# A layer norm on one engine, the start of the next stage in a new order, and constant products in two gaps

## The chip, the cores and the metric

The kernel runs on the eight cores of one Trainium2 chip. The cores don't speak to each other: each computes 64 of the 512 prompt positions from beginning to end, with a short halo of earlier positions. The metric is the device time in microseconds of the slowest core. Cores 0 to 3 are one die, cores 4 to 7 the other.

## The reference

The computation is one step of a two-layer decoder. Layer 0 is a mixer of gated linear attention and retention, layer 1 a gated short convolution. After each of the two follows a layer norm, then a gated feed-forward with a causal convolution of width 3, then another layer norm:

```python
for layer in range(DEPTH):          # DEPTH = 2
    h = mixer(x)  or  short_conv(x)
    x = layer_norm(ALPHA * x + h, ln1_g[layer], ln1_b[layer])
    h = conv_ffn(x)                 # u = x @ w_in; conv; silu(g) * a; @ w_out
    x = layer_norm(ALPHA * x + h, ln2_g[layer], ln2_b[layer])

def layer_norm(x, g, b):
    mu, var = mean(x), mean((x - mu) ** 2)
    return (x - mu) * rsqrt(var + eps) * g + b
```

So there are four norms over 1024 features. The first three each stand between two stages; the fourth gives the output.

## The kernel before

A core holds 72 rows (`NT`: 64 own positions, 6 of halo, 2 of decoding). All weights come in 100 units of 1 MB (128 partitions by 8 tiles by 256 columns, or 2 tiles by 1024), which SyncE loads into a ring of 6, later 9 buffers. Every float32 product is made of three products of the faster float32r type: ScalarE copies a unit to a high part (`w_hi`, line 898), VectorE subtracts it and leaves a low part (`w_lo` or `late_lo`, line 1099), and TensorE (lines 592 to 594) adds up high x by high w, low x by high w and high x by low w. TensorE waits for a unit with `wait_split(e, n)`, which is a count of low parts made; VectorE makes these one after the other in the order of the units, where its program says `split_to(limit)` (units below the limit).

The order of each engine's work is written out by hand, and each engine works its list in order; semaphores tie them together.

A norm goes so. TensorE has added the stage's output up in two banks (`ACCUM`). VectorE (`norm`, lines 1340 to 1375) first splits the first unit of the next stage (`split_to(last_unit + 2)`), then adds x, takes the statistics by halves of 512 features, and makes the normed rows `x_tok`, half by half (lines 1357 to 1365). ScalarE makes the root and centres the second half (`xn`, line 1020); GpSimd multiplies that half by the gain (`gain_half`, lines 565 to 569); VectorE's last step for it scales and adds the bias. TensorE turns `x_tok` by eight transposes (`norm_turn`, line 815), ScalarE copies four of them at a time to `x_hi` (line 1026), VectorE subtracts for `x_lo` (line 1372). After the first norm VectorE then makes twelve updates of the retention state (`ret_inc`, line 1304); after each of the first three it splits four more units (`split_to(last_unit + AHEAD - 1)`).

The next stage begins on TensorE with `rows_of(..., first=True)` (lines 819 to 832): for each of two units, after `wait_split`, eight feature tiles with three products each, 24 products a unit; in the first unit each half of the tiles waits for its `x_ready`, which counts `x_lo`. Both units write to one bank. After them ScalarE copies the rows out (`copy_rows`, line 1034), TensorE turns them back (line 841), and ScalarE and VectorE make the convolution and the gate.

GpSimd otherwise loads the next norm's gain and bias rows (`load_rows`) and stores state to memory.

Of the kernel before, what the change touches and what calls it, by code (L numbers as in the profile page):

```python
# [27 lines left out]
P = 128  # L28
# [215 lines left out]
def build(nc, x_slots, x_rows, w_low, w_units, gate_up, vecs_in, tabs_in, masks_in, gla_in, ret_in, ln_rows, ret_rows, gla_row,  # L244
# [4 lines left out]
    def sem(name):  # L249
        if name not in made:  # L250
            made[name] = ctx.enter_context(nc.semaphore(name))
        return made[name]
# [18 lines left out]
    with ctx:  # L271
# [124 lines left out]

        ACCUM, ROWS, TURNED, NORMED = (2, 0), (1, 3), (4, 5), (6, 7)
        rows_done, rows_copied, turned = sem("rows_done"), sem("rows_copied"), sem("turned")
        h_ready, out_done, x_ready = sem("h_ready"), sem("out_done"), sem("x_ready")
        H_FIRST = {"mix": 0, 0: N_MIXOUT, "sc": N_MIXOUT + NQ, 1: N_MIXOUT + NQ + N_GROUPS}  # L400
        GROUP = {0: 0, "sc": NQ, 1: NQ + N_GROUPS}
# [60 lines left out]
        def wait_split(e, n):  # L462

            e.wait_ge(lo_made, n + 1)
# [46 lines left out]
        @block.gpsimd  # L511
        def _(e):
            e.memset(a_lr[:, :], 1.0).then_inc(sem("a_cleared"), 1)
            e.dma_start(up[:, :], gate_up).then_inc(sem("up_loaded"), 16)
            e.memset(la_win[:, :, :], 0.0)
            e.memset(k_g[:, :, :], 0.0)
            e.memset(q_g[:, :, :], 0.0)
            e.memset(dk[:, :, :], 0.0)
            e.memset(sc_g[:, :, :], 0.0)
            e.memset(q_gd[:, :, :, :], 0.0)  # L520
            e.memset(q_rd[:, :, :, :], 0.0)
            e.memset(k_t[:, :, :, :], 0.0)
            e.memset(q_t[:, :, :, :], 0.0).then_inc(sem("cleared"), 1)

            e.wait_ge(sem("la_pre_made"), 1)
            e.wait_ge(sem("tabs_loaded"), 16)
            e.tensor_scalar(gate_t[:, LAST - 1, :], la_pre[:, LAST, :], tab("is_rest"), None, ALU.mult).then_inc(sem("later_summed"), 1)
            e.tensor_tensor(gate_t[:, LAST, :], la_pre[:, 0, :], la_pre[:, 1, :], ALU.add)
            for c in range(LAST - 2, -1, -1):
                e.wait_ge(sem("later_summed"), LAST - 1 - c)  # L530
                e.tensor_tensor(gate_t[:, c, :], gate_t[:, c + 1, :], la_pre[:, c + 1, :], ALU.add).then_inc(sem("later_summed"), 1)
            e.tensor_tensor(gate_t[:, LAST, :], gate_t[:, LAST, :], la_pre[:, 2, :], ALU.add).then_inc(sem("later_summed"), 1)

            e.wait_ge(sem("vecs_loaded"), 16)
            o, n = VEC["ffn_past0"][0], DEPTH * 2 * NU * NSAMP
            m = 2 * KD * NSAMP
            e.dma_start(past_out[:, 0:n], vecs[:, o:o + n]).then_inc(sem("stored"), 16)
            e.dma_start(past_out[:, n:n + m], vec("sc_past", 0, m)).then_inc(sem("stored"), 16)

            e.wait_ge(sem("state_added"), 2 * NC)  # L540
            for j in range(2):
                e.dma_start(ret_g[:, j, :], ret_rows[j].partition_broadcast(NT)).then_inc(sem("ret_rows_loaded"), 16)

            e.wait_ge(sem("gla_row_loaded"), 16)
            for j in range(2):
                wait_piece(e, "win", "r_g", j)
            e.tensor_tensor(z_r["r_g"][:, :, :], z_r["r_g"][:, :, :], bc(gla_g[:, :], 1, GH), ALU.mult).then_inc(sem("gla_gained"), 1)
            e.wait_ge(sem("ret_rows_loaded"), 32)
            for j in range(2):
                wait_piece(e, "win", "g_r", j)  # L550
            for j in range(2):
                e.tensor_tensor(ret_g[:, j, :], ret_g[:, j, :], z_r["g_r"][:, :, :].rearrange("p h v -> p (h v)"), ALU.mult).then_inc(sem("ret_gained"), 1)
            e.wait_ge(sem("f_g_made"), 1)
            e.dma_start(gla_new, f_g[:, :, :, :]).then_inc(sem("stored"), 16)
            def load_rows(n):
                if n:
                    e.wait_ge(sem("x_tok_made"), 2 * n)
                e.dma_start(rows[:, 0, :], ln_rows[n, 0].partition_broadcast(NT)).then_inc(sem("rows_loaded"), 16)
                e.dma_start(rows[:, 1, :], ln_rows[n, 1].partition_broadcast(NT)).then_inc(sem("rows_loaded"), 16)


            e.wait_ge(piece_done, len(pieces))
            load_rows(0)

            def gain_half(n):

                e.wait_ge(sem("half_centred"), n + 1)
                e.wait_ge(sem("rows_loaded"), 32 * (n + 1))
                e.tensor_tensor(xn[:, HALF:D], xn[:, HALF:D], rows[:, 0, HALF:D], ALU.mult).then_inc(sem("half_gained"), 1)

            gain_half(0)
            e.wait_ge(sem("f_r_made"), NV)
            e.dma_start(ret_new, f_r[:, :, :, :]).then_inc(sem("stored"), 16)
            load_rows(1)
            gain_half(1)
            e.wait_ge(sem("last_made0"), NQ)
            e.dma_start(last0, last[0][:, :, :]).then_inc(sem("stored"), 16)
            load_rows(2)
            gain_half(2)
            e.wait_ge(sem("lastc_made"), N_GROUPS)  # L580
            e.dma_start(last_c, lastc[:, :, :]).then_inc(sem("stored"), 16)
            load_rows(3)
            e.wait_ge(sem("last_made1"), NQ)
            e.dma_start(last1, last[1][:, :, :]).then_inc(sem("stored"), 16)
            gain_half(N_NORMS - 1)
            e.wait_ge(sem("stored"), 7 * 16)

        @block.tensor
        def _(e):
# [189 lines left out]
            def project(un, hi, lo, kk, n_k, norm):  # L779
# [9 lines left out]
                if kk + 2 < n_k:  # L789
                    mm.then_inc(unit_used, 1)  # L790

            def mix_out(i):

                if i == 0:
                    for n in range(len(pieces) - PROJ, len(pieces)):
                        if n % PROJ in ACCUM:
                            e.wait_ge(piece_free[n % PROJ], n // PROJ + 1)
                e.wait_ge(h_ready, i + 1)
                project(U_MIXOUT + i, hm_hi, hm_lo, 2 * i, KD, 0)
# [19 lines left out]
            def rows_of(un, r, units, norm, first):  # L819

                if r >= 2:
                    e.wait_ge(rows_copied, r - 1)
                elif r:
                    e.wait_ge(sem("f_r_made"), NV)
                for s in range(units):
                    wait_split(e, un + s)
                    wh, wl = parts(un + s, KD)
                    for k in range(KD):
                        if first and s == 0 and k % 4 == 0:
                            e.wait_ge(x_ready, 2 * norm + k // 4 + 1)  # L830
                        mm = products(ps[0:NT, ROWS[r % 2], s * UC:(s + 1) * UC], x_hi[:, k, :], x_lo[:, k, :], wh[:, k, :], wl[:, k, :], k == 0, k == KD - 1)
                    mm.then_inc(rows_done if s == units - 1 else unit_used, 1)

# [23 lines left out]

            norm_turn(0)
            ffn(0, 0)
            norm_turn(1)  # L860
            un = U_SC
            for j in range(N_GROUPS + SC_LAG):
# [9 lines left out]
                if j >= SC_LAG:  # L872
                    e.wait_ge(h_ready, H_FIRST["sc"] + j - SC_LAG + 1)
                    project(un, h_hi, h_lo, 2 * (j - SC_LAG), KD, 2)
                    un += 1
            norm_turn(2)
            ffn(1, 2)

        @block.scalar
        def _(e):  # L880
# [134 lines left out]
            def norm(n, last_unit):  # L1015
                split_to(last_unit + AHEAD - 3)
                e.wait_ge(sem("ln_var"), n + 1)
                e.activation(rstd[:, 0:1], ln_mean[:, 1:2], ACT.Sqrt, bias=eps[0:NT, :]).then_inc(sem("ln_root"), 1)

                e.activation(xn[:, HALF:D], xn[:, HALF:D], ACT.Identity, bias=ln_mean[:, 0:1], scale=-1.0).then_inc(sem("half_centred"), 1)  # L1020
                if n == N_NORMS - 1:
                    return
                for half in range(2):
# [58 lines left out]
        def _(e):  # L1082
# [257 lines left out]
            def norm(n, last_unit):  # L1340
# [12 lines left out]
                e.wait_ge(sem("ln_var"), n + 1)  # L1353
                e.wait_ge(sem("rows_loaded"), 32 * (n + 1))

                s = slice(0, HALF)
                link(e.scalar_tensor_tensor(xn[:, s], xn[:, s], ln_mean[:, 0:1], rows[:, 0, s], ALU.subtract, ALU.mult))  # L1357
                e.wait_ge(sem("ln_root"), n + 1)
                link(e.reciprocal(rstd[:, 0:1], rstd[:, 0:1]))
                e.scalar_tensor_tensor(x_tok[:, s], xn[:, s], rstd[:, 0:1], rows[:, 1, s], ALU.mult, ALU.add).then_inc(sem("x_tok_made"), 1)  # L1360

                s = slice(HALF, D)
                link(e.tensor_scalar(rstd[:, 1:2], rstd[:, 0:1], -1.0, None, ALU.mult))
                e.wait_ge(sem("half_gained"), n + 1)
                e.scalar_tensor_tensor(x_tok[:, s], xn[:, s], rstd[:, 1:2], rows[:, 1, s], ALU.mult, ALU.add).then_inc(sem("x_tok_made"), 1)
                if n == N_NORMS - 1:
                    return
                for half in range(2):
# [227 lines left out]
```

## Time and profile before

| | us |
|---|---|
| median of 3 runs | 482.47 (482.44 to 484.4) |
| the profiled execution | 482.22 |
| span of its slowest core (core 1) | 480.2 |
| median span, cores 0 to 3 | 479.8, mean clock 0.860 |
| median span, cores 4 to 7 | 476.0, mean clock 0.902 |
| core 1 busy: TensorE, VectorE, ScalarE, GpSimd | 436.6, 376.6, 278.5, 36.9 |

The profiled execution's own time is 2.0 us over the span of its slowest core. A busy time says nothing on its own: what bounds a stage is read from the stretch. The granted clock of TensorE is given as a share of 2.4 GHz; 0.50 is its lower level, 1.2 GHz. A float32 product of TensorE leaves two records in the trace, a float32r product one. Starts of TensorE's records follow one another faster than a record is long, since products overlap.

### The profile page before, as it was taken

The numbers are of one execution on the slowest core, as the hardware profiler recorded it, in microseconds if no ns is written. First come the engines' busy times: TensorE is split into PE (matmuls) and PEld (weight loads), VectorE is DVE, ScalarE is ACT, GpSimd is POOL, SyncE is SP. The second block draws the span as 40 slices with busy tenths as digits, with TensorE's granted clock in tenths as the row PEclk, the third lists the DMA queues.
The fourth block names the chain that finished last, engine by engine and source line by source line (L and its number), as shares of the span: only waits on it lengthen the run. The fifth ranks groups of instructions, "written<-read, shape, count | busy, mean of one in ns | idle before, by whom it ended". The sixth has DMA issues, their size and how long they took to land. (4 is left out here: it accounts for less than half of the span.)

```text
span 480.2 us, 7563 instructions; the slowest of 8 cores (475.2 to 480.2 us)
## 1 busy us (share of the span) xinstructions
PE 436.6 (91%) x2994; PEld 383.9 (80%) x2994; DVE 376.6 (78%) x661; ACT 278.5 (58%) x346; POOL 36.9 (8%) x44
## 2 busy tenths in 40 slices
PE   1998878999999997999999996999968999999993
PEld 0698768998899956998888873998938988888861
DVE  2576969722391169999999998879899999999985
ACT  3594501222382164897868885487454996788851
POOL 3024000000152002000000001000001000000001
PEclk9989879999799998988888887688887888888887
DMA  8999302222473299999999999599994999999200
GB/s 223 300 320 337 117 4 85 89 89 94 119 251 121 89 306 350 283 333 344 344 347 342 347 336 316 170 317 313 324 297 154 330 316 344 323 327 321 98 10 23
DMA packets 17573, 114.69 MB, mean 239 GB/s; under 512 B 2173, under 2 KB 2437, under 8 KB 4738
## 3 DMA queue, kind: packets, MB, share of 16 engines
q1 hardware_dynamic: 16162, 109.94, 69.3%
q0 software_dynamic: 1376, 4.26, 2.8%
q8 instruction: 24, 0.39, 0.3%
q14 instruction: 11, 0.09, 0.1%
HBM read 112.35 MB, written 1.84 MB: 238 GB/s over the span
## 5 line engine op out<-in xcount | busy, mean ns | idle before, releaser
L1099 DVE TENSOR_TENSOR w_lo<-w_raw,w_hi 128x2048 fp32r<-128x2048 f32 x58 | 131.8, 2303 | 30.3 <-ACT w_hi L898 30.3
L898 ACT ACTIVATE w_hi<-w_raw 128x2048 fp32r<-128x2048 f32 x58 | 108.6, 1912 | 1.9 <-DMA w_raw<-w_units 1.9
L592 PE MATMUL ps<-w_hi,x_hi 128*72 128x256 f32 x320 | 97.3, 304 | 1.2 <-DVE w_lo L1099 0.8
L593 PE MATMUL ps<-w_hi,x_lo 128*72 128x256 f32 x320 | 96.8, 303 | 0.0
L594 PE MATMUL ps<-w_lo,x_hi 128*72 128x256 f32 x312 | 94.8, 304 | 0.0
L592 PE MATMUL ps<-w_hi,xp_hi 128*128 128x256 f32 (+1 forms) x280 | 85.0, 303 | 1.1 <-DVE xp_lo L1114 0.7
L593 PE MATMUL ps<-w_hi,xp_lo 128*128 128x256 f32 (+1 forms) x280 | 82.1, 293 | 0.0
L594 PE MATMUL ps<-w_lo,xp_hi 128*128 128x256 f32 (+1 forms) x280 | 82.0, 293 | 0.0
L592 PEld LDWEIGHTS ps<-w_hi,xp_hi 128*128 128x128 f32 (+1 forms) x280 | 53.7, 192 | 4.7 <-issue 2.0
L593 PEld LDWEIGHTS ps<-w_hi,xp_lo 128*128 128x128 f32 (+1 forms) x280 | 53.8, 192 | 0.1
L592 PEld LDWEIGHTS ps<-w_hi,x_hi 128*72 128x72 f32 x320 | 51.5, 161 | 2.9 <-DVE w_lo L1099 1.0
L594 PEld LDWEIGHTS ps<-w_lo,xp_hi 128*128 128x128 f32 (+1 forms) x280 | 53.8, 192 | 0.0
L593 PEld LDWEIGHTS ps<-w_hi,x_lo 128*72 128x72 f32 x320 | 51.7, 162 | 1.1
L594 PEld LDWEIGHTS ps<-w_lo,x_hi 128*72 128x72 f32 x312 | 50.6, 162 | 0.0
L1034 ACT ACTIVATE u_tok<-ps,tabs 72x512 f32<-72x512 f32 (+1 forms) x30 | 19.6, 654 | 52.6 <-PE ps L594 52.6
L1099 DVE TENSOR_TENSOR late_lo<-late_raw,w_hi 128x2048 fp32r<-128x2048 f32 x19 | 42.8, 2286 | 4.2 <-ACT w_hi L898 4.2
L594 PE MATMUL ps<-late_lo,x_hi 128*72 128x256 f32 x136 | 41.4, 304 | 0.0
L592 PE MATMUL ps<-late_hi,x_hi 128*72 128x256 f32 x128 | 39.6, 309 | 0.2 <-DVE x_lo L1372 0.2
L593 PE MATMUL ps<-late_hi,x_lo 128*72 128x256 f32 x128 | 39.4, 308 | 0.0
L592 PE MATMUL ps<-w_hi,h_hi 128*72 128x512 f32 x80 | 35.4, 443 | 0.6 <-DVE h_lo L1414 0.6
L898 ACT ACTIVATE w_hi<-late_raw 128x2048 fp32r<-128x2048 f32 x19 | 35.6, 1914 | 0.0
L593 PE MATMUL ps<-w_hi,h_lo 128*72 128x512 f32 x80 | 34.7, 433 | 0.0
(239 smaller groups left out, 706.2 us busy)
## 6 DMA issues: line engine op xcount, KB each, us to landing
w_raw<-w_units SPq DMA_DIRECT2D x73, 1024.0 KB, 7.7
late_raw<-w_units SPq DMA_DIRECT2D x27, 1024.0 KB, 7.6
rows<-ln_rows POOLq DMA_DIRECT2D x8, 288.0 KB, 7.4
xp_raw<-x_slots SPq DMA_DIRECT2D x4, 512.0 KB, 8.2
tabs<-tabs_in SPq DMA_DIRECT2D x1, 817.0 KB, 18.9
ret_new<-f_r POOLq DMA_DIRECT2D x1, 768.0 KB, 9.1
ss_r<-ret_in SPq DMA_DIRECT2D x1, 512.0 KB, 26.8
vecs<-vecs_in SPq DMA_DIRECT2D x1, 384.0 KB, 25.2
```

What stands on the lines that cost most here:

```text
L592: e.matmul(out, hi, wh, start=start, stop=False)
L593: e.matmul(out, lo, wh, start=False, stop=False)
L594: return e.matmul(out, hi, wl, start=False, stop=stop)
L898: e.activation(lead_of(n), raw(n), ACT.Copy).then_inc(hi_made, 1)
L1034: e.activation(u_tok[:, r % 4, 0:tiles * P], ps[0:NT, ROWS[r % 2], 0:tiles * P], ACT.Copy, scale=tab("is_token", NT)).then_inc(rows_copied, 1)
L1099: e.tensor_tensor(low(n), raw(n), lead_of(n).bitcast(F32), ALU.subtract).then_inc(lo_made, 1)
```

## The change

Three edits. In the norm, ScalarE's centring and GpSimd's gain of the second half go; VectorE does for both halves the two steps that it did for the first. TensorE issues six float32 products of constants into a bank not in use, after the first feed-forward and after the short convolution, ahead of `norm_turn`. And `rows_of` of a stage's first two units waits for both units at once and then goes by halves of the features: for each half, once `x_hi` is made, high by high and high by low products of both units, then, once `x_lo` is made, low by high.

```diff
+        WARM, WARM_BANK = 6, 4
...
-            def gain_half(n):
-                e.wait_ge(sem("half_centred"), n + 1)
-                e.wait_ge(sem("rows_loaded"), 32 * (n + 1))
-                e.tensor_tensor(xn[:, HALF:D], xn[:, HALF:D], rows[:, 0, HALF:D], ALU.mult).then_inc(sem("half_gained"), 1)
...
+            def keep_warm():
+                for i in range(WARM):
+                    e.matmul(ps[0:NT, WARM_BANK, 0:2 * P], ident[:, 0:NT], tabs[:, 0:2 * P], start=True, stop=True, skip_group_check=True)
...
+                if first:
+                    wait_split(e, un + 1)
+                    for half in range(2):
+                        e.wait_ge(sem("x_hi_made"), 2 * norm + half + 1)
+                        for s in range(units):
+                            wh, wl = parts(un + s, KD)
+                            out = ps[0:NT, ROWS[r % 2], s * UC:(s + 1) * UC]
+                            for k in range(4 * half, 4 * half + 4):
+                                e.matmul(out, x_hi[:, k, :], wh[:, k, :], start=k == 0 and s == 0, stop=False, skip_group_check=True)
+                                e.matmul(out, x_hi[:, k, :], wl[:, k, :], start=False, stop=False, skip_group_check=True)
+                        e.wait_ge(x_ready, 2 * norm + half + 1)
+                        for s in range(units):
+                            wh, wl = parts(un + s, KD)
+                            out = ps[0:NT, ROWS[r % 2], s * UC:(s + 1) * UC]
+                            for k in range(4 * half, 4 * half + 4):
+                                mm = e.matmul(out, x_lo[:, k, :], wh[:, k, :], start=False, stop=k == KD - 1, skip_group_check=True)
+                            if half:
+                                mm.then_inc(rows_done if s == units - 1 else unit_used, 1)
+                    return
...
             ffn(0, 0)
+            keep_warm()
             norm_turn(1)
...
+            keep_warm()
             norm_turn(2)
...
-                e.activation(xn[:, HALF:D], xn[:, HALF:D], ACT.Identity, bias=ln_mean[:, 0:1], scale=-1.0).then_inc(sem("half_centred"), 1)
...
-                s = slice(HALF, D)
-                link(e.tensor_scalar(rstd[:, 1:2], rstd[:, 0:1], -1.0, None, ALU.mult))
-                e.wait_ge(sem("half_gained"), n + 1)
-                e.scalar_tensor_tensor(x_tok[:, s], xn[:, s], rstd[:, 1:2], rows[:, 1, s], ALU.mult, ALU.add).then_inc(sem("x_tok_made"), 1)
+                for i in range(2):
+                    s = slice(i * HALF, (i + 1) * HALF)
+                    link(e.scalar_tensor_tensor(xn[:, s], xn[:, s], ln_mean[:, 0:1], rows[:, 0, s], ALU.subtract, ALU.mult))
+                    if i == 0:
+                        e.wait_ge(sem("ln_root"), n + 1)
+                        link(e.reciprocal(rstd[:, 0:1], rstd[:, 0:1]))
+                    e.scalar_tensor_tensor(x_tok[:, s], xn[:, s], rstd[:, 0:1], rows[:, 1, s], ALU.mult, ALU.add).then_inc(sem("x_tok_made"), 1)
```

The two `split_to` calls of VectorE's `norm` stay as they are.

## Rows read from the trace of the kernel before

**Rows 1.** Busy time by stretch, core 1: stretch, length, engines, clock, DMA share, GB/s

```profile
220.00:240.00 20.00, 20.00 (x134) 17.57 (x133) 19.51 (x31) 15.01 (x20) 0.00 (x0) 0.81 0.99 341
```

**Rows 2.** The same stretch, core 6 (PE, PEld, DVE, ACT, POOL, clock, DMA, GB/s)

```profile
220.00:240.00 20.00, 19.70 (x148) 17.33 (x147) 19.79 (x37) 17.50 (x22) 0.00 (x0) 1.00 1.00 347
```

**Rows 3.** Timeline of VectorE, second norm: start us, us, engine, line, operation

```profile
297.19 0.75 DVE L1357 SCALAR_TENSOR_TENSOR xn<-xn,ln_mean,rows 72x512 f32<-72x512 f32 x1 [0.25 <-DVE ln_mean L1352]
...
298.16 1.60 DVE L1360 SCALAR_TENSOR_TENSOR x_tok<-xn,rstd,rows 72x512 f32<-72x512 f32 x1
...
299.86 0.75 DVE L1365 SCALAR_TENSOR_TENSOR x_tok<-xn,rstd,rows 72x512 f32<-72x512 f32 x1
...
301.89 0.46 DVE L1372 TENSOR_TENSOR x_lo<-ps,x_hi 128x288 fp32r<-128x288 f32 x1 [0.39 <-ACT x_hi L1026]
302.26 2.28 DVE L1099 TENSOR_TENSOR w_lo<-w_raw,late_hi 128x2048 fp32r<-128x2048 f32 x1
```

**Rows 4.** Timeline of TensorE, second norm and the next stage's start

```profile
294.82 0.43 PE L594 MATMUL ps<-w_lo,h_hi 128*72 128x512 f32 x1
299.82 1.59 PE L815 MATMUL ps<-tabs,x_tok 72*128 72x72 f32 x8 [4.57 <-DVE x_tok L1360]
301.64 0.46 PE L592 MATMUL ps<-late_hi,x_hi 128*72 128x256 f32 x1 [0.24 <-DVE x_lo L1372]
...
305.95 0.31 PE L594 MATMUL ps<-w_lo,x_hi 128*72 128x256 f32 x1
...
309.63 0.30 PE L592 MATMUL ps<-w_hi,x_hi 128*72 128x256 f32 x1
```

**Rows 5.** Busy time by half microseconds, core 1, first and second norm (granted clock: third last)

```profile
186.50:187.00 0.50, 0.50 (x5) 0.50 (x4) 0.50 (x4) 0.50 (x1) 0.00 (x0) 0.50 0.97 295
...
189.50:190.00 0.50, 0.50 (x5) 0.50 (x4) 0.50 (x1) 0.08 (x1) 0.44 (x2) 0.59 1.16 426
...
299.50:300.00 0.50, 0.18 (x2) 0.18 (x3) 0.47 (x3) 0.00 (x0) 0.26 (x1) 0.50 0.89 344
...
306.00:306.50 0.50, 0.50 (x6) 0.50 (x5) 0.50 (x1) 0.00 (x0) 0.00 (x0) 0.81 0.00 0
```

**Rows 6.** Timeline of GpSimd, second norm

```profile
297.96 1.25 POOL L569 TENSOR_TENSOR xn<-xn,rows 72x512 f32<-72x512 f32 x1 [106.99 <-ACT xn L1020]
```

**Rows 7.** Line 1360 in all norms: duration in ns, least, median, most

```profile
L1360 DVE SCALAR_TENSOR_TENSOR x_tok<-xn,rstd,rows x4: 1599/1816/1817, 182.4 to 474.8; 72x512 f32<-72x512 f32 x4
```

**Rows 8.** Timeline of TensorE, float32 products in the first mixer

```profile
41.20 0.59 PE L648 MATMUL ps<-gate_t,ones 128*128 128x256 f32 x2
41.63 0.59 PE L647 MATMUL ps<-la_pre,tabs 128*128 128x256 f32 x2
```

**Rows 9.** Line 647: records of its four calls, durations in ns

```profile
L647 PE MATMUL ps<-la_pre,tabs x8: 379/379/454, 40.7 to 43.6; 128*128 128x256 f32 x8
```

**Rows 10.** Timeline of VectorE behind the third norm

```profile
363.83 8.89 DVE L1099 TENSOR_TENSOR w_lo<-w_raw,w_hi 128x2048 fp32r<-128x2048 f32 x4
```

**Rows 11.** Timeline of TensorE, third norm and the next stage's start

```profile
361.39 1.59 PE L815 MATMUL ps<-tabs,x_tok 72*128 72x72 f32 x8 [4.57 <-DVE x_tok L1360]
363.21 0.46 PE L592 MATMUL ps<-w_hi,x_hi 128*72 128x256 f32 x1 [0.24 <-DVE x_lo L1372]
...
370.75 0.28 PE L592 MATMUL ps<-w_hi,x_hi 128*72 128x256 f32 x1
```

**Rows 12.** Timeline of VectorE behind the first norm

```profile
187.18 1.67 DVE L1304 SCALAR_TENSOR_TENSOR f_r<-ss_r,ps 128x128 f32<-128x128 f32 x8
188.76 2.28 DVE L1099 TENSOR_TENSOR w_lo<-w_raw,w_hi 128x2048 fp32r<-128x2048 f32 x1
```

**Rows 13.** Timeline of TensorE, first norm and the next stage's start

```profile
185.07 0.47 PE L815 MATMUL ps<-tabs,x_tok 72*128 72x72 f32 x4 [0.38 <-DVE x_tok L1365]
...
191.10 0.34 PE L592 MATMUL ps<-w_hi,x_hi 128*72 128x256 f32 x1 [0.77 <-DVE w_lo L1099]
...
193.98 0.28 PE L592 MATMUL ps<-w_hi,x_hi 128*72 128x256 f32 x1
```

More of the change, by code:

```diff
@@ L563, in _ @@
             load_rows(0)
-            def gain_half(n):
-                e.wait_ge(sem("half_centred"), n + 1)
-                e.wait_ge(sem("rows_loaded"), 32 * (n + 1))
-                e.tensor_tensor(xn[:, HALF:D], xn[:, HALF:D], rows[:, 0, HALF:D], ALU.mult).then_inc(sem("half_gained"), 1)
-            gain_half(0)
             e.wait_ge(sem("f_r_made"), NV)
@@ L574, in _ @@
             load_rows(1)
-            gain_half(1)
             e.wait_ge(sem("last_made0"), NQ)
@@ L578, in _ @@
             load_rows(2)
-            gain_half(2)
             e.wait_ge(sem("lastc_made"), N_GROUPS)
@@ L584, in _ @@
             e.dma_start(last1, last[1][:, :, :]).then_inc(sem("stored"), 16)
-            gain_half(N_NORMS - 1)
             e.wait_ge(sem("stored"), 7 * 16)
@@ L828, in rows_of @@
                     for k in range(KD):
-                        if first and s == 0 and k % 4 == 0:
-                            e.wait_ge(x_ready, 2 * norm + k // 4 + 1)
                         mm = products(ps[0:NT, ROWS[r % 2], s * UC:(s + 1) * UC], x_hi[:, k, :], x_lo[:, k, :], wh[:, k, :], wl[:, k, :], k == 0, k == KD - 1)
@@ L1354, in norm @@
                 e.wait_ge(sem("rows_loaded"), 32 * (n + 1))
[L1356 to L1360, printed above, removed]
-                s = slice(HALF, D)
-                link(e.tensor_scalar(rstd[:, 1:2], rstd[:, 0:1], -1.0, None, ALU.mult))
-                e.wait_ge(sem("half_gained"), n + 1)
-                e.scalar_tensor_tensor(x_tok[:, s], xn[:, s], rstd[:, 1:2], rows[:, 1, s], ALU.mult, ALU.add).then_inc(sem("x_tok_made"), 1)
+                for i in range(2):
[5 more added lines that the diff above has]
+                    e.scalar_tensor_tensor(x_tok[:, s], xn[:, s], rstd[:, 0:1], rows[:, 1, s], ALU.mult, ALU.add).then_inc(sem("x_tok_made"), 1)
                 if n == N_NORMS - 1:
```

## The prediction

> **What bounds the kernel now.** I read the view by stretches first, core by core. In the inner part of the feed-forward stage the slowest core (core 1) has TensorE busy for all of 20 us, VectorE for 19.51, at a granted clock of 0.81 [rows 1]. On a core of the other die the same stretch has a clock of 1.00, and there VectorE fills the time with 19.79 of 20 us [rows 2]. So on core 1, which sets the time, TensorE sets the pace between norms, with VectorE close behind; a delay of TensorE's start in a stage is passed on to its end.
>
> Next the timelines of VectorE and TensorE around the second norm (after the first feed-forward). The reader sees there [rows 3, 4]: TensorE's last projection product starts at 294.82; VectorE's last steps of the norm; eight transposes from 299.82; and at 301.64 the first product of the next stage. In between VectorE makes the low parts of the new x, the second half starting at 301.89, and only behind these, from 302.26 to 304.54, the low part (w_lo) of weight unit un+1, the second of the next stage. (The first, un, was split ahead of the norm by the call `split_to(last_unit + 2)`, whose limit is un+1 and not included.) The 48 products of un and un+1 end where the next unit begins, at 309.63: 20 of them up to 305.95 at 0.2155 us each, 28 after that at 0.131. The step is the clock: 0.50 (the lower level, 1.2 GHz) at 299.5, after TensorE had done nothing for 4.57 us, and 0.81 at 306.0 [rows 4, 5].
>
> **The change part by part, against the profiled execution's 482.22 us.**
>
> *Norm on VectorE.* The first half's final step took 1.60 to 1.82 us, while GpSimd's 1.25 us multiplication ran beside it [rows 3, 6, 7]; the same operation on the second half, without GpSimd, took 0.75 [rows 3]. GpSimd's step goes, so I take 0.75 (bounds 0.75 and 1.82). VectorE then does three such steps where it had one long one, a 0.14 us step and one of 0.75: start to start 0.77 each, so 2.3 us from 298.16 to the end, 300.5, against 300.6 before (299.86 + 0.75). Gain at the second norm 0.14; at the others, where the long step is 1.82, about 0.4. The first half is ready 0.85 to 1.07 earlier. ScalarE loses a centring step that lay in a gap in which it waits for the transposes: nothing. GpSimd's queue loses a wait; its row loads behind it wait for x_tok anyway and are needed a stage later: nothing. The last norm has no stage after it and keeps its 0.4: **-0.4**.
>
> *Constant products.* Six float32 products of 256 columns, in the second and third norm's gap. Line 647 ran four such calls and left eight records, and two records take 0.43 us at clock 1.0 (41.20 to 41.63) [rows 8, 9]. So one call is 0.43, or 0.53 at 0.81, six are 3.2: from about 295.1 to 298.3. The first transposes can start at 298.95 (298.16 + 0.75), so they are not held up: cost nothing. If the price were twice that (stationary operand of another shape), TensorE would come to the transposes at 301.5, 2.5 us late, and x_lo, the split behind it and the start would be about 2 us later in two norms: the upper bound is +4, the lower one nothing.
>
> *The new start of the stage.* This is the term that decides. `rows_of` now waits first for `wait_split(e, un + 1)`, that is for the low parts of both units, and only then begins with x_hi of the first half. But the diff leaves VectorE's order as it is: x_lo of both halves, in the first norm twelve state updates, and then the split of un+1. What queues behind the waiting TensorE is everything in its program order: the products, the transposes of the next groups, the projections; for the products wait ScalarE's copy of the rows, and for that the next conversions. So TensorE starts not at x_hi of the first half but after VectorE's 2.28 us split:
> - second norm: 304.54 less the 0.14 gained = 304.4, start 304.45, against 301.64 [rows 3, 4];
> - third norm: the splits begin at 363.83, the first takes 2.28, less 0.4: start 365.8, against 363.21 [rows 10, 11];
> - first norm: eight of the state updates from 187.18, split from 188.76 to 191.04; TensorE already waited 0.77 us for it before its 25th product, at 191.10 [rows 12, 13]. Less 0.4 the start is 190.7, but with 48 products still to do, of which 24 had been done by then.
>
> The length of the 48 products hangs on the clock. Before, they took 7.99 us (second norm) and 7.54 (third, 363.21 to 370.75). At the full clock of the stretch all the way they would take 48 x 0.131 = 6.3, and in the other two 48 x 0.117 = 5.6 (24 products from 191.10 to 193.98, the first one a little longer). Now look at what the wait does: from the last transpose (about 301.3, 362.6 and 185.2) TensorE has nothing to do for 3.1, 3.2 and 5.5 us. The clock fell to 0.50 at 186.5 in the first norm too, soon after eight transposes and the first products, and rose within 189.5 to 190.0: 3.4 us low [rows 5]. So the constant products keep the engine occupied before the transposes, and the clock falls behind them. I take the low level to cost the first 3.4 us of each stage, the shortest of the three stretches seen (the others: 4.3 in the second norm; in the third 4.2, since 7.54 is 1.92 over 48 x 0.117, and 1.92 / (0.2155 - 0.117) = 19.5 products): 16 products at 0.2155, 32 at the faster rate: 7.6 us in the second norm, 7.2 in the other two.
> - first: 190.7 + 7.2 = 197.9, against 193.98: **+3.9**
> - second: 304.45 + 7.6 = 312.05, against 309.63: **+2.4**
> - third: 365.8 + 7.2 = 373.0, against 370.75: **+2.2**
>
> Bounds: with no low level +2.3, +1.1 and +0.7; with it twice as long (32 products low) +5.5, +3.8 and +3.8.
>
> *Order of the products.* The same 48, each with its own weight load; in the rows three products follow at one pace, whichever operand they load. Nothing. The high parts first were to hide the making of x_lo, but the wait for un+1 ends after x_lo is made. Unit un's buffer is freed only near the end of the 48, later than after its 24: its reload waits with TensorE, no extra.
>
> Sum: 3.9 + 2.4 + 2.2 - 0.4 = 8.1 us. Profiled execution 482.22 + 8.1 = 490.3; the median of the runs is 0.25 higher, so **490.5**.
>
> A sentence from the Trainium skill beside this ("TensorE: Matmul & The Clock Gate", "Loop structure matters more than you think"): matmuls that follow one another keep the clock up, and a long wait between them lets it drop; for the constant products alone that would mean the full clock at the start of the two later stages, which is the second rival below. The same page ("Part 4: PE-mode transpose") says that transposes don't count as activity in the same way; the fall at 186.5 just behind transposes agrees with that [rows 5], and by this rule the low level stays in all three norms.
>
> **The rivals.**
>
> *The second unit's low part is there in time (faster).* If VectorE had split un+1 before x_lo, the start would hang on x_hi and the transposes: about 301.3 and 362.65, at the full clock, 307.6 and 368.3, that is -2.0 and -2.5; the first norm and the last would give -0.4 each: 5.3 us less, 477. It decides from the point where un+1's low part is made no later than x_hi of the second half. Against it: the first split behind x_lo stands at 302.26 and in the first norm TensorE waits for just this one [rows 3, 13]. This is also the case in which the change does what its words say. Chance 0.04.
>
> *The constant products hold the clock up (slower, but by less).* Then the low level costs nothing in any norm: 2.3 + 1.1 + 0.7 - 0.4 = 3.7, 486. For it: they fill 3.2 of the 4.57 us of quiet. Against: the first norm has none, and the new quiet lies behind them. Chance 0.14.
>
> *VectorE's slack takes the delay in.* If core 1's die keeps the clock of the other, VectorE is the pace of the first feed-forward [rows 2], and up to all of the 3.9 us there is hidden: 4.2 left, 486.5. Against: TensorE's 20.00 of 20 at 0.81 [rows 1]. Chance 0.12.
>
> *The constant products are dearer than I think*, +4 as above: 494.5. Chance 0.06.
>
> The forecast has 0.64. Within 0.5% (2.4 us, about what a measurement of this kernel can tell from no change) the time comes only where the second and third rival meet (3.7 - 2.3 = +1.4): 0.03. Faster 0.04, slower 0.93. The range reaches from both milder rivals, 486, to a low level twice as long in most norms, 494.5 (all three: 495).
>
> **What would show it.** In the profile after: the first product of each stage released by VectorE's w_lo and not by x_lo, some 3.1 us (second norm) and 5.5 (first) after the last transpose; the final steps on VectorE all near 0.75; twelve records of the constant products, over before the transposes; the granted clock at 0.50 when the 48 products begin. The prediction is wrong if the first products follow x_hi within half a microsecond, or if the stage's end does not move with its start.

## The result, and the profile after

The changed kernel is slower: 489.21 us, median of five executions (489.11 to 504.57), against 482.44 for the kernel before in the same five rounds (481.65 to 484.4). The ratio is 1.0146, 95% interval 1.0097 to 1.0195. Executions in which a whole die was disturbed are left out of the ratios in this document. The profiled execution took 489.81 us; its slowest core is core 7.

Each core of the profiled execution, with its span and the mean granted clock of TensorE:

```profile
core 0: 485.8 us, clock 0.885
core 1: 486.7 us, clock 0.888
core 2: 478.9 us, clock 0.940
core 3: 481.6 us, clock 0.936
core 4: 480.1 us, clock 0.936
core 5: 476.3 us, clock 0.943
core 6: 486.0 us, clock 0.894
core 7: 488.0 us, clock 0.890
```

Two cores of each die had a lower clock than the other two. Before, the four cores of die 0 had 0.858 to 0.861 and those of die 1 about 0.90.

VectorE behind the first norm on core 7 (start, us, engine, line, operation, idle time before it and what ended that); it answers to [rows 12]:

```profile
187.16 0.46 DVE L1383 TENSOR_TENSOR x_lo<-ps,x_hi 128x288 fp32r<-128x288 f32 x1 [0.64 <-ACT x_hi L1039]
188.32 1.66 DVE L1317 SCALAR_TENSOR_TENSOR f_r<-ss_r,ps 128x128 f32<-128x128 f32 x8
189.91 2.28 DVE L1112 TENSOR_TENSOR w_lo<-w_raw,w_hi 128x2048 fp32r<-128x2048 f32 x1
```

TensorE on core 7, first norm; it answers to [rows 13]:

```profile
186.21 0.47 PE L811 MATMUL ps<-tabs,x_tok 72*128 72x72 f32 x4 [0.98 <-DVE x_tok L1375]
192.24 0.49 PE L829 MATMUL ps<-w_hi,x_hi 128*72 128x256 f32 x1 [5.56 <-DVE w_lo L1112]
...
195.73 1.91 PE L836 MATMUL ps<-w_hi,x_lo 128*72 128x256 f32 x8
197.43 0.41 PE L829 MATMUL ps<-w_hi,x_hi 128*72 128x256 f32 x1
...
200.49 0.28 PE L583 MATMUL ps<-w_hi,x_hi 128*72 128x256 f32 x1
```

The same engine around the second norm, to be held against [rows 4]:

```profile
298.89 3.32 PE L786 MATMUL ps<-tabs 128*72 128x256 f32 x12
302.56 0.52 PE L811 MATMUL ps<-tabs,x_tok 72*128 72x72 f32 x4 [0.35 <-DVE x_tok L1375]
304.01 0.52 PE L811 MATMUL ps<-tabs,x_tok 72*128 72x72 f32 x4 [0.93 <-DVE x_tok L1375]
307.77 0.46 PE L829 MATMUL ps<-late_hi,x_hi 128*72 128x256 f32 x1 [3.24 <-issue]
```

And in the third:

```profile
371.08 0.46 PE L829 MATMUL ps<-w_hi,x_hi 128*72 128x256 f32 x1 [3.24 <-issue]
...
374.54 1.57 PE L836 MATMUL ps<-w_hi,x_lo 128*72 128x256 f32 x8
375.94 0.30 PE L829 MATMUL ps<-w_hi,x_hi 128*72 128x256 f32 x1
```

Two things are to be seen. Ahead of the first product of a stage TensorE now stands still: 5.56 us for w_lo in the first norm, 3.24 in the second and third (there "issue" stands where the releaser should; in the second, VectorE's split of un+1 ran from 305.38 to 307.66 just before). And the 48 products that follow begin at the lower level. In the stretches of core 7 (length, TensorE, weight loads, VectorE, ScalarE, GpSimd, granted clock, DMA share, GB/s) the clock is 0.50 as they begin, and in the first norm it is still 0.55 five microseconds later:

```profile
192.50:193.00 0.50, 0.50 (x4) 0.50 (x4) 0.50 (x1) 0.00 (x0) 0.00 (x0) 0.50 1.02 430
197.50:198.00 0.50, 0.50 (x4) 0.50 (x3) 0.50 (x1) 0.00 (x0) 0.00 (x0) 0.55 0.70 156
220.00:240.00 20.00, 20.00 (x149) 17.49 (x148) 19.79 (x36) 17.23 (x27) 0.00 (x0) 1.00 0.99 336
...
308.00:308.50 0.50, 0.50 (x4) 0.50 (x4) 0.50 (x1) 0.50 (x1) 0.00 (x0) 0.50 0.24 57
311.00:311.50 0.50, 0.50 (x6) 0.50 (x5) 0.50 (x1) 0.00 (x0) 0.00 (x0) 0.81 0.00 0
```

To see where the time went, I took three marks from each norm: VectorE's mean (`ln_mean`), ScalarE's first copy of the rows of the next stage, and the next norm's mean. Slowest core before (core 1) against slowest core after (core 7), us:

| | before | after | difference |
|---|---|---|---|
| start to the first mean | 181.14 | 182.75 | +1.6 (ahead of every edit) |
| first mean to first copy | 13.04 | 17.94 | +4.9 |
| from there to the second mean | 102.55 | 99.85 | -2.7 |
| second mean to first copy | 13.11 | 14.85 | +1.7 |
| from there to the third mean | 48.46 | 48.47 | 0 |
| third mean to first copy | 12.65 | 15.44 | +2.8 |
| from there to the fourth mean | 102.66 | 102.77 | +0.1 |
| fourth mean to the end | 6.6 | 5.93 | -0.7 |

The sum, +7.8, is the difference of the spans (488.0 less 480.2). The three new starts cost 9.4 us. Most of the -2.7 is no gain of the edits: in the inner part of the first feed-forward core 7 had a clock of 1.00 (above), where core 1 had had 0.81 [rows 1]. Within the kernel before's own execution core 6, which had 1.00 there [rows 2], needed 100.47 us for the same distance, 2.1 less than core 1.

### The profile page after: what moved, and what is told of

It is laid out like the page before. It is cut to its first block and busy times, and to the rows that moved or that the text cites. A ratio compares the mean times of both kernels' runs of the same rounds, so it can differ in the third digit from the quotient of the medians.

```text
span 488.0 us, 7595 instructions; the slowest of 8 cores (476.3 to 488.0 us)
## 1 busy us (share of the span) xinstructions
PE 431.7 (88%) x3018; PEld 378.4 (78%) x3018; DVE 373.4 (77%) x661; ACT 276.2 (57%) x342; POOL 31.7 (6%) x40
## 5 line engine op out<-in xcount | busy, mean ns | idle before, releaser
L583 PE MATMUL ps<-w_hi,x_hi 128*72 128x256 f32 x288 | 84.5, 293 | 0.0
L584 PE MATMUL ps<-w_hi,x_lo 128*72 128x256 f32 x288 | 84.2, 292 | 0.0
L585 PE MATMUL ps<-w_lo,x_hi 128*72 128x256 f32 x272 | 79.6, 293 | 0.0
L584 PEld LDWEIGHTS ps<-w_hi,x_lo 128*72 128x72 f32 x288 | 44.1, 153 | 1.0
L583 PEld LDWEIGHTS ps<-w_hi,x_hi 128*72 128x72 f32 x288 | 44.0, 153 | 1.1
L585 PEld LDWEIGHTS ps<-w_lo,x_hi 128*72 128x72 f32 x272 | 41.6, 153 | 0.0
L1112 DVE TENSOR_TENSOR w_lo<-w_raw,late_hi 128x2048 fp32r<-128x2048 f32 x14 | 31.7, 2284 | 8.7 <-ACT late_hi L913 8.7
L585 PE MATMUL ps<-late_lo,x_hi 128*72 128x256 f32 x128 | 37.2, 291 | 0.0
L584 PE MATMUL ps<-w_hi,h_lo 128*72 128x512 f32 x80 | 33.6, 420 | 0.0
L583 PE MATMUL ps<-late_hi,x_hi 128*72 128x256 f32 x112 | 32.7, 292 | 0.0
## 6 DMA issues: line engine op xcount, KB each, us to landing
w_raw<-w_units SPq DMA_DIRECT2D x73, 1024.0 KB, 10.2
```

Of the source, the lines that this page charges most:

```text
L583: e.matmul(out, hi, wh, start=start, stop=False)
L584: e.matmul(out, lo, wh, start=False, stop=False)
L585: return e.matmul(out, hi, wl, start=False, stop=stop)
L1112: e.tensor_tensor(low(n), raw(n), lead_of(n).bitcast(F32), ALU.subtract).then_inc(lo_made, 1)
```

## The experiments

Theory A is the prediction's: the loss is the wait for the second unit's low part, which VectorE makes too late, and the low clock that follows. The rivals put it on the other edits (norm steps, constants) or on the new order of the products. The twelve kernels ran in three groups of four, each group on one chip with the kernel before beside it: median 474.15 us there in the first group, 473.92 in the second, 479.81 in the third. In the third only two of 29 executions of the kernel before, 474.11 and 474.49 us, had a mean clock over 0.93 on every core; in the others some cores had about 0.9 or less. So ratios hold within a group, in the third only with the clocks beside them, and between groups I compare stages.

The stages first, since most verdicts rest on them. Medians over the cores of each profiled execution whose mean clock was over 0.93 (at 0.81 TensorE sets another pace): the three distances between means, and in the last column the first copy after each mean, us. "Before" and "after" are the executions of the second group.

| kernel | distances | sum | first copy |
|---|---|---|---|
| before | 113.6, 60.3, 110.7 | 284.6 | 13.1, 13.0, 12.0 |
| after | 117.6, 60.7, 114.0 | 292.3 | 17.9, 14.6, 14.8 |
| before + new start alone | 117.8, 63.6, 114.0 | 295.3 | 18.2, 16.2, 15.3 |
| before + wait alone | 117.3, 63.5, 114.0 | 294.8 | 17.9, 16.2, 15.3 |
| after, old start | 112.1, 56.3, 110.5 | 278.9 | 12.6, 10.2, 11.3 |
| after, unit by unit | 112.3, 56.3, 110.4 | 279.0 | 12.6, 10.2, 11.1 |
| the same, in the third group | 112.8, 56.3, 110.4 | 279.6 | 13.3, 10.2, 11.1 |
| the same without constants (4 cores) | 114.0, 57.2, 110.7 | 281.9 | 13.8, 11.1, 11.5 |
| after, split ahead of x_lo | 112.4, 60.1, 112.5 | 285.0 | 13.4, 13.1, 13.4 |
| before + norm steps | 112.1, 59.5, 110.7 | 282.3 | 12.6, 12.1, 11.5 |
| before + constants | 112.5, 59.3, 110.5 | 282.3 | 13.05, 12.0, 11.8 |

A distance moves by about 1 us with no edit behind it. The constants alone change nothing ahead of the second mean, and still have 112.5 where the kernel before has 113.6; two of that kernel's own cores have 112.5 and 112.8. The place in the second distance is seen near the end of the short convolution: TensorE waits 2.2 us for VectorE, and the last products then run at 0.50 on core 0 (first two lines) and at 1.00 on core 1 of the same execution (last two):

```profile
345.98 0.55 PE L592 MATMUL ps<-late_hi,h_hi 128*72 128x512 f32 x1 [2.18 <-DVE h_lo L1414]
348.00:348.50 0.50, 0.50 (x3) 0.27 (x2) 0.12 (x1) 0.00 (x0) 0.00 (x0) 0.50 1.13 344
...
348.04 0.45 PE L592 MATMUL ps<-late_hi,h_hi 128*72 128x512 f32 x1 [2.17 <-DVE h_lo L1414]
349.00:349.50 0.50, 0.50 (x4) 0.29 (x3) 0.50 (x1) 0.00 (x0) 0.00 (x0) 1.00 0.89 311
```

From the first copy to the third mean it is 47.3 us on core 0 and 46.1 on core 1. So the first copies carry the argument, and a distance counts only where it moves by clearly more than 1 us.

**One part undone, one part alone.** The changed kernel with the old `rows_of`; norm steps and constants stay:

```diff
-                if first:
-                    wait_split(e, un + 1)
...
+                        if first and s == 0 and k % 4 == 0:
+                            e.wait_ge(x_ready, 2 * norm + k // 4 + 1)
```

> The changed kernel with the old start of the stage (each unit waits for its own low part, three products per tile in the old order); the norm on VectorE and the constant products stay. Theory A (the wait for the second unit's low part is the whole loss): first copy of rows some 13.0 us after the first norm's mean as before (17.9 in the changed kernel), a little earlier by the 0.4 us that the norm gains, time 480 to 482 us. Theory B (the norm on VectorE or the constant products cost time too, for example by keeping the die's clock at 0.81): above 483 us.

Measured: 474.70 us, ratio 0.9947 (0.9909 to 0.9985). The whole loss goes, and a little more. The absolute time expected was for a chip on which the kernel before takes 482; the ratio is what is to be compared. The first copy after the first mean came at 12.6 us, as theory A says. Then the other way round, the kernel before with the new `rows_of` alone (the `+` lines of the third edit):

> The kernel before with only the new start of the stage. Theory A: the whole loss is here, and without the norm's 0.4 us a norm and without the constant products it is a little larger than the changed kernel's: 489 to 491 us; first copies about 18.3, 15.2 and 15.9 us after the means. Theory B: less than half of the loss, under 486 us.

Measured: 488.15 us, ratio 1.0273 (1.0240 to 1.0305). The start alone makes the whole loss and more than the three edits together.

**The same loss on a chip at the full clock.** Before and after once more, unchanged:

> The kernel before once more, on the chip of this call, for its stages: at a granted clock of 1.00 in all stages the first copies of rows should come some 13.2 us after each mean and the first feed-forward's norms should lie 113.6 us apart, as on the undisturbed die of the first profile; about 474 us.

> The changed kernel once more, on the chip of this call. Theory A (the wait for the second unit's low part): the loss stands in the starts of the stages whatever the clock is, first copies 18.0, 14.6 and 14.8 us after the means; where the kernel before takes 474 us, 482 to 486 us, ratio about 1.02. Theory D (the difference seen first was mostly that of the clock granted to a die in the single runs): ratio under 1.01.

Measured: 473.11 in one execution, and 485.04 us, ratio 1.0242 (1.0217 to 1.0266). Here the cores of the kernel before had mean clocks of 0.945 to 0.953, and the loss is 11.1 us instead of 6.8. On the slowest core of after (core 3) the distances add up to 295.4, against 284.0 on the slowest of before (core 7): 11.4. But core 3 is one of two cores on which the clock stayed at 0.50 longer behind the second norm (first copy at 16.05 us, 14.6 at the median). By the medians of the table the loss is 7.7 us (292.3 less 284.6); in the first comparison it is 7.9 between cores 6 of the two kernels, both at 1.00 in the first feed-forward (299.4 less 291.5). So at the same clock the change costs some 8 us. Of what separates 6.8 from 11.1, 2.1 us are the first feed-forward that the kernel before spent at 0.81 on the core that sets the time; the rest is not taken apart here. The expectation for the kernel before missed in its third norm: 12.0 us instead of 13.2.

**The wait or the order.** The kernel before, its products in the old order, with nothing added but the wait:

```diff
+                if first:
+                    wait_split(e, un + 1)
```

> The kernel before with one wait added: TensorE waits for the low part of the second unit ahead of the first unit's products, whose order stays as it was. Theory A: the time of the kernel with the new start alone (488 us where the kernel before takes 474), within 1 us. Theory C (the order of products costs): clearly less, 480 us or under.

Measured: 487.84 us, ratio 1.0289 (1.0271 to 1.0306), within the interval of the kernel with the whole new start. The wait is the loss; behind it the order of the products costs nothing that can be measured, and brings nothing. Core 7 of this kernel at the second norm, VectorE and TensorE:

```profile
306.18 2.28 DVE L1101 TENSOR_TENSOR w_lo<-w_raw,late_hi 128x2048 fp32r<-128x2048 f32 x1
308.56 0.46 PE L592 MATMUL ps<-late_hi,x_hi 128*72 128x256 f32 x1 [3.24 <-DVE w_lo L1101]
```

It is the 3.24 us of the changed kernel to the digit, and here the releaser is named. In the kernel before on this chip the same product waits for x_lo, and only 0.24:

```profile
298.83 0.46 PE L592 MATMUL ps<-late_hi,x_hi 128*72 128x256 f32 x1 [0.24 <-DVE x_lo L1372]
```

**Two cures.** First, the changed kernel with the second unit split ahead of x_lo (VectorE's `norm`, behind the last x_tok):

```diff
+                split_to(last_unit + 3)
```

> The changed kernel with one call moved: VectorE makes the low part of the second unit before x_lo (behind x_tok) and not after it and the state updates. Theory A: TensorE starts when that split ends, some 2.3 us after x_tok, so about 4.0 us earlier in the first norm and 1.5 us earlier in the two others; about 484 us, if the first feed-forward is bound by VectorE it gains less, 486. Theory C (the order of the products costs by itself, by bank or weight loads, whenever it starts): still 488 us or more.

Measured: 476.96 us, ratio 1.0041 (1.0005 to 1.0076). Most of the loss is gone, but the 2.28 us on VectorE have only moved: x_lo now lies behind them. Core 7, first norm, VectorE and TensorE:

```profile
185.65 2.28 DVE L1112 TENSOR_TENSOR w_lo<-w_raw,w_hi 128x2048 fp32r<-128x2048 f32 x1
187.85 0.81 DVE L1384 TENSOR_TENSOR x_lo<-ps,x_hi 128x288 fp32r<-128x288 f32 x2
187.98 0.49 PE L829 MATMUL ps<-w_hi,x_hi 128*72 128x256 f32 x1 [1.73 <-DVE w_lo L1112]
```

Second, the changed kernel going unit by unit: it waits for un alone, does its 16 products with x_hi by halves, then its 8 with x_lo, and takes un+1 in the old way behind it:

```diff
-                    wait_split(e, un + 1)
+                    wait_split(e, un)
...
-                for s in range(units):
+                for s in range(int(first), units):
```

> The changed kernel with the high parts first, but of the first unit alone: TensorE waits for the first unit only, makes its 16 products with x_hi, then its 8 with x_lo, and only then waits for the second unit. Theory A: TensorE starts right behind the transposes, first copy about 12.5 us after the mean in all norms, 479 to 482 us. Theory C: the order costs, 485 us or more.

Measured: 474.25 us, ratio 0.9939 (0.9903 to 0.9976). High parts first without the wait. Its stages are those of the old start with the other two edits, to 0.2 us, and so is its time where every core had a mean clock over 0.93 (470.5 against 470.2 us, five executions each, with 474.0 before): here too the order brings nothing of its own. TensorE on core 7 at the second norm, and then the stretches there:

```profile
294.34 2.75 PE L786 MATMUL ps<-tabs 128*72 128x256 f32 x12
298.00 0.47 PE L811 MATMUL ps<-tabs,x_tok 72*128 72x72 f32 x4 [0.91 <-DVE x_tok L1370]
299.45 0.47 PE L811 MATMUL ps<-tabs,x_tok 72*128 72x72 f32 x4 [0.98 <-DVE x_tok L1370]
...
303.11 0.34 PE L583 MATMUL ps<-late_hi,x_hi 128*72 128x256 f32 x1 [0.38 <-DVE w_lo L1107]
```

```profile
300.00:300.50 0.50, 0.50 (x7) 0.50 (x6) 0.10 (x1) 0.50 (x2) 0.50 (x2) 1.00 1.19 377
303.00:303.50 0.50, 0.39 (x3) 0.39 (x4) 0.50 (x2) 0.50 (x1) 0.00 (x0) 1.00 0.88 287
```

Products follow the second four transposes at once and go on at 300, with the clock at 1.00. Unit un+1, the one that the changed kernel waited for at the start, now makes TensorE wait 0.38 us in the middle.

In the first norm un+1's split still comes late, 2.74 us; on core 3 the clock falls in this wait, and there and on core 4 the first copy comes at 13.8 us instead of 12.6. So I put it ahead of the state updates as well, in the unit-by-unit kernel:

> The kernel that starts with the high parts of the first unit alone, and with the second unit's split moved ahead of the twelve state updates in the first norm. Theory A: in the first norm TensorE finds the second unit ready 2.4 us earlier, first copy 10.2 to 11 us after the mean instead of 12.6, as in the other two; where VectorE is the pace of the first feed-forward (clock 1.00) the end of it moves by less than 1 us, where TensorE is (0.81) by some 1.5 to 2. In time 0 to 2 us under the kernel without that move (ratio to the kernel before 0.990 to 0.994). Theory E (VectorE's order in the first norm doesn't matter, since something else is late): first copy still at 12.5.

Measured: 472.72 us, ratio 0.9965 (0.9934 to 0.9995). The first copy came at 11.1 us instead of 12.6 (10.2 to 11 were expected), but the distance of the means stayed 112.3, though a single distance is no finer than 1 us: the head start is lost again before the next norm. In that feed-forward at a clock of 1.00 VectorE is busy throughout (19.79 of 20 us in the stretch of after shown above), which fits, though this run doesn't show that it is the reason.

**What the two good edits bring, apart.** The kernel before with the norm steps alone, with the constants alone, and the unit-by-unit kernel without and with the constants:

> The kernel before with only the norm's steps on VectorE. Forecast from the first profile: x_tok is done 0.14 to 0.4 us earlier in each of four norms, 0.4 at the end; about 1 to 1.5 us less in all (ratio 0.997 to 0.998). Rival: the first half's earlier transposes take the quiet before the stage in two and the clock is granted otherwise; then up to 3 us less (0.994) or nothing (1.000).

> The kernel before with only the constant products in the second and third norm's gap. If they hold the clock up where no new wait stands behind them: first copies 1.2 to 1.7 us earlier after the second and third mean (11.3 to 11.7 where the kernel before has 12 to 13), about 2 to 3 us less (ratio 0.994 to 0.996). If the clock falls behind them all the same: first copies as before, ratio 1.000.

> The kernel that starts with the high parts of the first unit alone, without the constant products. If the products are what keeps the clock at 1.00 over the second norm: the clock falls to 0.50 there, first copies some 1.5 us later (11.7 against 10.2), 2 to 3 us more than with them. If not: the same time as with them.

> The kernel that starts with the high parts of the first unit alone, with the constant products, on the chip of this call, beside the three others: 469 to 474 us where the kernel before takes 474, ratio 0.992 to 0.996; first copies 12.6, 10.2 and 10.2 to 11.2 us after the means.

Measured: 473.92 us, ratio 0.9918 (0.9875 to 0.9962); 476.08, 0.9923 (0.9869 to 0.9978); 473.24, 0.9909 (0.9863 to 0.9954); 471.17, 0.9842 (0.9781 to 0.9903). These ratios overlap and carry the mixed clocks of the kernel before in this group, so they don't rank the four, and the 0.9842 in particular is not the size of the gain. The executions in which every core had a mean clock over 0.93 are better to compare: medians 473.0, 473.2, 473.1 and 471.1 us (six, six, eight and five of them), against the 474.11 and 474.49 of the kernel before. So each edit alone is worth about 1 us, the unit-by-unit start without the constants no more than the norm steps that it holds, and with them about 3. The expected ratios 0.997 to 0.998 (norm steps) and 0.994 to 0.996 (constants) are to be held against these times, which give 0.997 and 0.998: the first came out, the second promised more.

The first copies after the second mean agree: 13.0 us before, 12.1 with the norm steps alone, 12.0 with the constants alone, 10.2 with both. (The second distance falls by 4.0 with both, but 1.2 of that lies at the end of the short convolution, shown above.) The stretches say why. Constants alone, core 0: the clock is 1.00 over the gap and falls less than a microsecond after the stage's first product at 297.81. Seven cores have their first copy at 12.0; core 6 keeps 1.00 and has it at 10.7.

```profile
298.00:298.50 0.50, 0.50 (x6) 0.50 (x5) 0.45 (x2) 0.50 (x2) 0.40 (x1) 1.00 1.08 429
299.00:299.50 0.50, 0.50 (x4) 0.50 (x3) 0.50 (x1) 0.50 (x1) 0.00 (x0) 0.50 1.11 304
302.00:302.50 0.50, 0.50 (x6) 0.50 (x5) 0.50 (x1) 0.00 (x0) 0.00 (x0) 1.00 0.66 156
```

Norm steps alone, core 0: TensorE is quiet for 3.5 us, and the stage begins low.

```profile
295.16 0.66 PE L805 MATMUL ps<-tabs,x_tok 72*128 72x72 f32 x4 [3.50 <-DVE x_tok L1351]
297.00:297.50 0.50, 0.50 (x5) 0.50 (x5) 0.00 (x0) 0.12 (x1) 0.50 (x2) 0.50 0.97 410
302.00:302.50 0.50, 0.50 (x6) 0.50 (x5) 0.50 (x1) 0.00 (x0) 0.00 (x0) 0.88 0.24 57
```

The unit-by-unit kernel without the constants has the same quiet of 3.5 us and also falls. Its first copy comes at 11.1 on three of the four cores counted, 0.9 us later than with the constants (1.5 were expected), and at 12.1 on the fourth. On core 1 the clock falls between 300.0 and 300.5, ahead of the first product at 300.77, so the order of the products didn't set it there:

```profile
298.84 0.47 PE L811 MATMUL ps<-tabs,x_tok 72*128 72x72 f32 x4 [3.51 <-DVE x_tok L1368]
300.00:300.50 0.50, 0.21 (x2) 0.21 (x3) 0.50 (x2) 0.00 (x0) 0.00 (x0) 0.60 0.74 311
```

With both, the quiet behind the constants is 0.91 us instead of 1.98, the real products follow, and on core 7 of the unit-by-unit kernel the clock stays (above). Not on every core: with the same quiet of 0.91 and 0.97 us core 1 of its second profiled execution has 0.50 behind the transposes. Its first copy comes 11.1 us after the mean, where five of the eight cores have 10.2 (seven of eight in the first execution).

```profile
297.36 0.47 PE L811 MATMUL ps<-tabs,x_tok 72*128 72x72 f32 x4 [0.91 <-DVE x_tok L1370]
298.80 0.74 PE L811 MATMUL ps<-tabs,x_tok 72*128 72x72 f32 x4 [0.97 <-DVE x_tok L1370]
299.00:299.50 0.50, 0.50 (x5) 0.50 (x5) 0.12 (x1) 0.00 (x0) 0.46 (x1) 0.50 0.23 98
```

So each of the two edits is worth about a microsecond in this norm without the other, together they mostly keep the clock, and with the wait of the third edit behind them the stage begins at the lower level again. What makes the clock fall on one core and not on the next is not shown.

The version that beats both kernels is the unit-by-unit one: ratios 0.9939 and 0.9842 against before in its two groups, and 0.7% less in both where every core had a mean clock over 0.93. It isn't better than the changed kernel with its old start by anything that these runs can tell.

## Why the prediction was right or wrong

The direction, the place and the mechanism came out: 489.2 against 490.5. Three of its steps missed in size or in kind, and that the totals lie so close is in part luck.

*The releaser of the start: right.* The first product waits for w_lo in the first norm and in the wait-only kernel, behind 5.56 and 3.24 us of quiet (5.5 and 3.1 were forecast); the second and third norm's wait has no releaser named in the changed kernel itself. Starts counted from the norm's own mean: first norm 9.49 us after it, 9.56 forecast; second 7.23, where 304.45 less 296.73 is 7.72; third 7.22, where 7.5 was forecast.

*The length of the 48 products: the term that was mis-sized.* I let the low level last 3.4 us in every stage. It lasted from 192.24 to about 197.9 in the first norm, 5.7 us: 2.3 us more, some 11 products at 0.21 us instead of 0.117, 1.05 us. That is the first start's +4.9 instead of +3.9. In the second norm it lasted 2.9 us (307.77 to about 310.65), and the start came to +1.7 instead of +2.4, 0.5 of it because the products began earlier than forecast. In the third the level lasted some 4.4 us (371.08 to about 375.5, from the pace of the eight products at 374.54), and the products behind it went at the 0.131 us of a clock of 0.81, where I had put 0.117: +2.8 instead of +2.2. The sum is 9.4 against 8.5: the errors have both signs, and one length for three norms was not borne out by rows. What set these lengths stays open.

*The delay is passed on in full: a miss in the first comparison, nearly right in the first feed-forward at one clock.* On the first chip only 2.2 of the first 4.9 us reached the next mean. It looks like the rival in which VectorE's slack takes the delay in, and the condition of that rival was there: a clock of 1.00 in the first feed-forward, VectorE at 19.79 of 20 us. But the second group has both kernels at that clock, and there the first copy came 4.8 us later and the next mean 4.0. The slack took in at most 0.8, not 3.9; and since two cores of the kernel before lie 0.8 to 1.1 nearer to the next mean with no edit at all, whether it took in anything is not shown. Of the -2.7, 2.1 is what the clock is worth in that stage (core 6 against core 1 of the kernel before). I had taken core 1's 0.81 for a property of the stage; it was that of one execution. Why after had 1.00 there is open. In the second distance of the second group only 0.4 of the 1.6 us of the first copy shows, because the last products of the short convolution ran at 1.00 on most cores of after and at 0.50 on most cores of before (46.1 and 47.3 us behind the first copy, on six of the eight cores each).

*Constants at no cost: right.* Twelve records, 3.32 us on core 7 and 2.75 at the full clock, over 0.35 us before the transposes. *That the stage begins low in spite of them: right.* On core 7 the clock stood at 0.81 behind the transposes, fell in the quiet behind them (0.61 from 307.0 to 307.5) and was 0.50 with the first products. Where the products follow at once, in the unit-by-unit kernel, it mostly stays; why not on all cores is open, and so is what the transposes themselves do to it. The Trainium skill's rule ("TensorE: Matmul & The Clock Gate", "Loop structure matters more than you think") that matmuls close on one another stay at the full clock, and long waits between them lose it, agrees with core 7 of the unit-by-unit and of the changed kernel, 1.00 behind 0.98 us of quiet and 0.50 behind 3.24, and not with the core shown that fell behind 0.97.

*Norm steps: right in kind, too small in size.* Eight steps near 0.75 us, and the last norm 0.7 shorter (0.4 forecast). VectorE reached the split of un+1 4.84 us after the second and third mean instead of 5.53, so 0.7 earlier where 0.14 and 0.4 were forecast:

```profile
L1375 DVE SCALAR_TENSOR_TENSOR x_tok<-xn,rstd,rows x8: 746/747/748, 184.0 to 484.7; 72x512 f32<-72x512 f32 x8
```

*Order of the products, nothing: right*, by the wait-only kernel, and by the unit-by-unit one beside the old start.

*The rival on the faster side* (un+1 split in time, 477): the split ahead of x_lo comes nearest to its condition, and gives 1.0041, no gain. The condition itself was met in no run: on core 7 the split ended at 187.93, and x_hi's second half was made by 186.70. The rival left out that VectorE's 2.28 us must go somewhere, and ahead of x_lo they are on the path as well. *The constants hold the clock up*: on seven of eight cores not even alone, and not in the changed kernel, where the wait follows. *Constants dearer*: no sign of it.

So the forecast was nearer than its steps: the starts cost 0.9 more than forecast, the first mean came 1.6 later for reasons ahead of the edits, and one stage gave 2.7 back, most of it by its granted clock. On the chip at the full clock the same change cost 11.1 us, not 8.1.

## What to carry to other kernels

Before a consumer's wait is drawn together over two producers' results, look where the second stands in its producer's program order: here "high parts first" bought nothing, because the wait reached past the very work that it was meant to hide. Work that only kept an engine's clock up paid here mainly together with a shorter gap behind it; shorten the gap and fill it in the same change, and read the clock in half-microsecond stretches up to the first products behind. And compare stages on cores with the same granted clock before a difference is put down to an edit.

## What the runs showed of the hardware

A clock of 0.81 was granted to some cores of a die and not to the others: from 320 to 340 us after had it on cores 0, 1, 6 and 7, and 1.00 on 2 to 5; from 220 to 240 all eight had 1.00. In the kernel before it was all of die 0 from 220 to 240, and all eight cores from 320 to 340. Which cores it was differed from run to run, and one chip showed it in no profiled core. What sets it is open.

A stage at 0.81 and the same stage at 1.00 have different bounds: in one execution of the kernel before, 102.55 us from the first copy to the next mean on core 1 at 0.81, where TensorE is busy for 20.00 of 20 us, and 100.47 on core 6 at 1.00, where VectorE is busy for 19.79 and TensorE for 19.70 [rows 1, 2].
